# Token tiles of a two-layer mixer: the attention's gate columns joined with the retention's columns in five tiles

### Which function is being tuned?

```python
for l in range(DEPTH_2):          # 2 layers
    x = x + 0.5 * swiglu(rms_norm(x, ffn1_norm[l]), ...)
    u = rms_norm(x, mix_norm[l])                       # [256, 1024]
    (a_q, a_k, a_v, b_x, b_b, b_c,
     c_q, c_kc, c_vc, c_ks, c_vs, c_kw, c_vw, c_g,
     d_q, d_k, d_v, d_g, gate_logits) = jnp.split(u @ w_in[l], SPLIT_POINTS, axis=-1)
    y_a = swa_sink_mixer(a_q, a_k, a_v, ...)           # 8 heads of 64, 2 key heads
    y_b = short_conv_mixer(b_x, b_b, b_c, conv_w[l])
    y_c = nsa_mixer(c_q, c_kc, c_vc, c_ks, c_vs, c_kw, c_vw, c_g, ...)
    y_d = retention_mixer(d_q, d_k, d_v, d_g, ...)
...
# in nsa_mixer: c_g has 24 columns, 3 gates for each of 8 heads
gates = jax.nn.sigmoid(gate_logits.astype(jnp.float32)).astype(q.dtype)
# in retention_mixer: d_q and d_k have 256 columns each, d_v 512
q = rotary(heads(q, h), pos)
k = rotary(heads(k, h), pos) * (RET_QK_DIM ** -0.5)
```

### Which lines change?

The 24 gate columns are placed ahead of the retention's columns in `PB`, as they stand in the weights, and the 1048 columns are cut into five tiles: four of 210 columns and one of 208 (tiles 7 to 11), in place of four of 256 and one of 24. The transfers, the products and the copies follow these widths. The sigmoid of the gate columns becomes an operation of its own, in place in `PB`, and tile 11 is copied plainly. VectorE waits for its own copy of tile 9 too before it rotates the retention's heads.

```diff
--- before.py
+++ after.py
@@ -61,9 +61,13 @@
 C_A, C_BX, C_CQ, C_KC, C_KS, C_G, C_DQ, C_DV, C_DG, C_GATES = 0, 768, 2304, 2816, 3072, 3584, 3608, 4120, 4632, 5144
 
 
-PB_AQ, PB_AK, PB_AV, PB_CQ, PB_KS, PB_VS, PB_KW, PB_VW, PB_DQ, PB_DV, PB_G = (
-    0, 512, 640, 768, 1280, 1408, 1536, 1664, 1792, 2304, 2816)
-PB_W = PB_G + 24
+PB_AQ, PB_AK, PB_AV, PB_CQ, PB_KS, PB_VS, PB_KW, PB_VW, PB_G, PB_DQ, PB_DV = (
+    0, 512, 640, 768, 1280, 1408, 1536, 1664, 1792, 1816, 2328)
+PB_W = PB_DV + 512
+
+
+TOK_AT = [256 * m for m in range(7)] + [PB_G + 210 * m for m in range(5)] + [PB_W]
+TOK_W = [TOK_AT[m + 1] - TOK_AT[m] for m in range(12)]
 NORMED = 1664
 
 FB_K, FB_V, FB_CK, FB_CV, FB_U, FB_VV, FB_W = 512, 640, 768, 896, 1024, 1536, 2048
@@ -666,9 +670,11 @@
                         step(u, turns, 0)
 
                 ffn(L_FFN1, 0)
-                for i, c0 in enumerate([0, 256, 512, C_CQ, C_CQ + 256, C_KS, C_KS + 256, C_DQ, C_DQ + 256, C_DV, C_DV + 256]):
+                for i, c0 in enumerate([0, 256, 512, C_CQ, C_CQ + 256, C_KS, C_KS + 256]):
                     cols(L_TOK + i, w_in2, c0)
-                cols(L_TOK + 11, w_in2, C_G, C_G + 24)
+                for m in range(7, 12):
+                    c0 = C_G + TOK_AT[m] - PB_G
+                    cols(L_TOK + m, w_in2, c0, c0 + TOK_W[m])
                 for i, c0 in enumerate([C_BX + 256 * j for j in range(6)] + [C_KC]):
                     cols(L_FEAT + i, w_in2, c0)
                 for i in range(4):
@@ -1179,12 +1185,10 @@
                                           slot(n)[:, 256 * k:256 * k + 256], start=(k == 0), stop=(k == KC - 1))
                             if m == 1 and t == 0:
                                 rstd_rows(l * 3 + 2)
-                    elif m < 11:
+                    elif m < 12:
                         if m == RAW:
                             pe.wait_ge(zt_ready, l * KC + KC)
-                        last = tok_tile(ZT, n, 4 + m % 4, 256)
-                    elif m == 11:
-                        last = tok_tile(ZT, n, 4 + m % 4, 24)
+                        last = tok_tile(ZT, n, 4 + m % 4, TOK_W[m])
                     else:
                         for c in range(2):
                             for k in range(KC):
@@ -1643,8 +1647,10 @@
                 act.wait_ge(tile_out_v, nv + 3)
                 fn(SQ2, PB[:, :, 0:NORMED], ACT.Square, scale=HD ** -0.5).then_inc(head_squares, 1)
                 for m in (8, 10):
-                    tile(m, PB[:, :, 256 * m:256 * m + 256])
-                tile(11, PB[:, :, PB_G:PB_G + 24], ACT.Sigmoid, n=24)
+                    tile(m, PB[:, :, TOK_AT[m]:TOK_AT[m + 1]], n=TOK_W[m])
+                wait_tile(act, 7, TILE_BY, na, nv)
+                fn(PB[:, :, PB_G:PB_G + 24], PB[:, :, PB_G:PB_G + 24], ACT.Sigmoid)
+                tile(11, PB[:, :, TOK_AT[11]:TOK_AT[12]], n=TOK_W[11])
                 act.wait_ge(head_sums, l + 2)
                 tile(13, BX[:, 2:4, :])
                 tile(15, YT[:, 1, 2:4, :])
@@ -2129,7 +2135,7 @@
                             last = ts(PB[:, t, 256 * m:256 * m + 256], src[:, t], rcol[:, t:t + 1], None, ALU.mult)
                         last.then_inc(tile_out_v, 1)
                     else:
-                        copy(PB[:, :, 256 * m:256 * m + 256], bank(m)).then_inc(tile_out_v, 1)
+                        copy(PB[:, :, TOK_AT[m]:TOK_AT[m + 1]], bank(m, TOK_W[m])).then_inc(tile_out_v, 1)
                     if m == 7:
                         dve.wait_ge(head_squares, l + 2)
                         reduce(hss[:, 0:52], ZP[:, 0:TT * NORMED].rearrange("p (h d) -> p h d", d=HD), AX_X, ALU.add
@@ -2163,6 +2169,7 @@
                         own.settle()
 
                 wait_tile(dve, 8, TILE_BY, na, nv)
+                wait_tile(dve, 9, TILE_BY, na, nv)
                 rotate(PB[:, :, PB_DQ:PB_DQ + 512].rearrange("p t (h d) -> p t h d", d=HD), "rope2", 8, RTa, RTb, write2)
```

### Where does the old version spend its time?

The page is one execution under the profiler, slowest core; times in us unless marked ns, Lnnn a source line. Parts: engine busy times, 40 slices in busy tenths (PEclk is TensorE's granted clock), DMA queues, the critical chain, the costliest instruction groups (busy, mean ns, idle before and its releaser), DMA issues. The chain is left out here.

```text
span 2947.8 us, 33998 instructions
## 1 busy us (share of the span) xinstructions
PE 2695.5 (91%) x14727; PEld 2081.8 (71%) x14727; DVE 521.5 (18%) x1131; ACT 358.9 (12%) x796; POOL 70.5 (2%) x86
## 2 busy tenths in 40 slices
PE   7989888788878888999998899999999998899999
PEld 5674444344435445888887788888888886788888
DVE  1421000000000011111224311111111214411111
ACT  2320101010101011000112201000000112201000
POOL 0000000000000000000100000000000100000000
PEclk9987778877877787999998999999999998999999
DMA  9658999999999999445551243445345551244340
GB/s 361 207 221 338 428 429 428 429 428 428 429 428 429 428 429 357 155 145 173 154 182 52 72 158 129 153 147 171 129 157 173 143 188 58 75 154 143 129 157 29
DMA packets 250957, 694.29 MB, mean 236 GB/s; under 512 B 12928, under 2 KB 194544, under 8 KB 225904
## 3 DMA queue, kind: packets, MB, share of 16 engines
q1 hardware_dynamic: 248400, 688.54, 62.3%
q10 hardware_dynamic: 2464, 4.39, 0.4%
HBM read 691.85 MB, written 1.05 MB: 235 GB/s over the span
## 5 line engine op out<-in xcount | busy, mean ns | idle before, releaser
L1118 PE MATMUL banks<-ZT,ring 128*128 128x256 f32 x2816 | 624.2, 380 | 0.0
L1118 PEld LDWEIGHTS banks<-ZT,ring 128*128 128x128 f32 x2816 | 535.8, 190 | 73.5 <-issue 0.5
L1018 PE MATMUL banks<-ring,BK 128*32 128x512 f32 x2048 | 279.2, 688 | 128.0 <-DMA ring<-in_w 114.7
L1134 PE MATMUL banks<-ZP,ring 128*128 128x256 f32 x1408 | 316.9, 379 | 0.0
L1018 PEld LDWEIGHTS banks<-ring,BK 128*32 128x32 f32 x2048 | 63.9, 118 | 327.4 <-DMA ring<-in_w 184.9
L1134 PEld LDWEIGHTS banks<-ZP,ring 128*128 128x128 f32 x1408 | 267.5, 190 | 36.4
L1331 PE MATMUL banks<-ZT,ring 128*128 128x256 f32 x1024 | 238.5, 387 | 0.0
L1331 PEld LDWEIGHTS banks<-ZT,ring 128*128 128x128 f32 x1024 | 197.4, 195 | 28.0 <-issue 0.5
L2068 DVE TENSOR_TENSOR ZP<-banks,RB 128x512 f32<-128x512 f32 x88 | 60.8, 691 | 686.7 <-PE banks L1118 686.6
L1047 PE MATMUL banks<-ring,GB 128*32 128x512 f32 x992 | 148.0, 739 | 0.0
L1617 ACT ACTIVATE ZP<-ZP 128x256 f32<-128x256 f32 x88 | 36.6, 416 | 838.2 <-DVE ZP L2068 838.2
(11 more groups left out here) (344 smaller groups left out, 2055.5 us busy)
## 6 DMA issues: line engine op xcount, KB each, us to landing
ring<-in_w SPq DMA_DIRECT2D x190, 2048.0 KB, 20.5
ring<-in_w_in SPq DMA_DIRECT2D x79, 1024.0 KB, 5.2
ring<-in_ffn_w_gate SPq DMA_DIRECT2D x44, 1024.0 KB, 5.4
ring<-in_ffn_w_up SPq DMA_DIRECT2D x44, 1024.0 KB, 7.9
ring<-in_ffn_w_down SPq DMA_DIRECT2D x44, 1024.0 KB, 4.9
ring<-in_w_mod SPq DMA_DIRECT2D x24, 1024.0 KB, 11.6
ring<-in_w_branch SPq DMA_DIRECT2D x16, 1024.0 KB, 6.4
ring<-in_w_out SPq DMA_DIRECT2D x12, 1024.0 KB, 5.0
```

Source lines behind the costliest of these rows:

```text
L1018: last = mm(ps[32 * j:32 * j + 32, 4 + b, :], XE[:, k, :], slot(n)[:, 512 * b:512 * b + 512], start=(k < 4), stop=(k >= 4))
L1118: last = mm(ps[:, 4 + q % 4, 256 * w:256 * w + 256], slot(n + w)[:, 256 * k + P * (q % 2):256 * k + P * (q % 2) + P], ZT[:, k, :], start=( ...
L1134: last = mm(ps[:, c // 2, 256 * (c % 2):256 * (c % 2) + 256], slot(n + 2)[:, D * (q % 2) + P * c:D * (q % 2) + P * c + P], FH[:, q % 4, :] ...
```

### What were the times without the change?

| | before |
|---|---|
| median of three runs | 2941.45 us |
| the profiled execution, its own time | 2949.61 us |
| its span in the trace | 2947.8 us |
| TensorE matmuls busy | 2695.5 us, 91% of the span |
| TensorE weight loads busy | 2081.8 us, 71% |
| VectorE busy | 521.5 us, 18% |
| ScalarE busy | 358.9 us, 12% |
| GpSimd busy | 70.5 us, 2% |
| mean granted TensorE clock | 0.915 |

### Faster or slower?

The kernel needs nearly the same time, 0.28% less.

The changed kernel takes 2936.55 us (median of 12 runs, 2930.39 to 2939.18); the kernel before took 2944.93 us (12 runs) beside it. The ratio is 0.9972, with a 95% interval of 0.9962 to 0.9982: about 8.4 us less, and by the interval 5.3 to 11.2 us less. Ratios with an interval are worked out over all runs of both kernels; the ratio of two medians can differ from them by up to 0.0007. The profiled execution took 2936.84 us, its span is 2935.0 us.

A forecast was written before the change was run, and what follows sets the result against it. The prediction took TensorE to bound the kernel in the token tiles: 31.3 us falls to 28.35 us a layer, 5.9 us less over two, with ScalarE's additions hidden. So 2941.45 - 5.9 = 2935.5 us, between 2929 and 2943 us.

The forecast's parts named there:

- TensorE bounds this stretch, and transfers don't stand in the way: Token tiles, both layers: TensorE busy throughout at clock 1.00, DMA engines at 0.56, so TensorE savings shorten the kernel.
- A record costs the larger of a floor of about 0.11 us and about 0.845 ns a column: TensorE matmul records: price is a floor, weight load included, or the columns; the change puts none below the floor.
- The sum: 2.95 us a layer, 5.9 us in all: Five tiles a layer: 31.3 us before, 28.35 us after, so 2.95 us less, 5.9 us for two layers.
- The time: 2935.5 us: Whole kernel: 2941.45 us less 5.9 us, predicted at 2935.5 us, between 2929 and 2943 us.
- The sigmoid and the copies are hidden: ScalarE: separate sigmoid and 0.6 us copy fit in its 13.2 us wait; VectorE's rotation already has the ninth tile.
- The other side: Weight ring reads at 840-byte steps make 210-column records as slow as 256: 3.3 us more a layer, kernel 2948 us.
- The milder rival: Matmul records: floor and columns add up, so nothing is gained and the kernel stays near 2941 us; no separate chance.

### Why the prediction held, and the term that it lacked

The main cause of the 8.4 us is that the changed kernel has no run of narrow matmul records. The larger part, 5.4 us by the traces, is the floor: a record takes 0.11 us at least, which 24 columns don't fill. The rest comes with the run: many narrow records in a row let the granted clock of TensorE fall, within the run or just behind it, which cost 1.8 us in the trace before and 3.4 us in that of the kernel with the old widths put back. With all of the change kept but the widths put back to 256, 256, 256, 256 and 24, the kernel took 2942.6 us against 2942.9 us of the kernel before (ratio 1.0002, 0.9989 to 1.0015).

**TensorE bounds this stretch, and transfers don't stand in the way.** Held. TensorE was busy for all of tiles 3 to 11 in both layers, before and after, and the DMA share rose only from 0.56 to 0.65.

**A record costs the larger of a floor of about 0.11 us and about 0.845 ns a column.** Held. The forecast took this from three sizes (24, 128 and 256 columns at 0.113, 0.125 and 0.216 us). Its 0.125 us for 128 columns was a busy time over 16 records, with the modelled end of the last one in it; from start to start it is (1520.03 - 1518.23)/16 = 0.1125 us, right at the floor. A cut at 232 and 120 columns adds two sizes: 31 records of 120 columns take 3.46 us (0.112 us each), as 31 of 24 columns do, and 232 take 0.197 us by busy time; the records of 210 and 208 columns take 0.178 us in the mean. That rules out a fixed part with columns on top of it, which would have made the new cut worth nothing. With 96 further 24-column records a layer put singly between wide ones, the kernel took 20.3 us more, 0.106 us each.

That the floor is the weight load was assumed; no run changed the weights of these tiles. One place in the trace before speaks for it. There, eight records with weights of only 15 columns (the second number behind the line: 128*15), and with 64 moving columns, more than 24, start (1542.77 - 1542.23)/8 = 0.0675 us apart at a clock of 1.00 (timeline of TensorE, 1540.5 to 1544 us):

```profile
1542.23 0.61 PE L1277 MATMUL banks<-ring,vrow 128*15 128x64 f32 x8
1542.77 1.50 PE L1287 MATMUL banks<-QT 64*128 64x128 f32 x22
```

So 0.11 us is not a price of every record; it goes with weights of 128 columns. The Trainium skill, "TensorE: Matmul & The Clock Gate", section "LDWEIGHTS (loading the stationary operand)", gives the columns of the weights divided by 1.2 as the nanoseconds of a weight load; for the 128 columns here that makes an estimate of 107 ns. The trace comes near to it, with 112 ns from one narrow record to the next at a clock of 1.00.

**The sum: 2.95 us a layer, 5.9 us in all.** It was slightly too large for what it counted, and lacked a term. The forecast set 31.3 us before against 28.35 us after for the five tiles. From start to start the new ones take 28.41 us, almost what was forecast; the old ones took 31.12 us and not 31.3. The 31.3 us was a sum of busy times, with the modelled ends of the last records in it, and the 28.35 us had no such ends. So the five tiles gain 2.71 us a layer; the whole stretch of tiles 3 to 11 went from 58.75 to 56.04 us, 5.4 us in two layers. The lacking term is the clock. The forecast read 1.00 over the whole of the tiles and stopped there; in the 10 us behind them the trace before has 0.83 in the first layer. That fall made the next six tiles, untouched by the change, take 43.3 in place of 41.5 us. It came in one layer of two in the trace before, in both with the widths put back, and in no layer of four traces without a run of narrow records (four in a row at most). So it is worth 1.8 us (one layer) to 3.4 us (both), and 5.4 with it makes 7.2 to 8.8 us, where 8.4 were measured. In the kernel with 96 further narrow records spread among wide ones, its own run of 32 cost 2.8 us behind it in one layer and nothing in the other. The split into two parts is read from the traces and not from the times: the interval of the gain, 5.3 to 11.2 us, holds 5.4 alone too, and with the 32 narrow records put one by one between wide ones, which keeps the floor and takes the fall away, the ratio was 0.9990 with an interval from 0.9975 to 1.0004.

**The time: 2935.5 us, where 2936.55 were measured.** That it came within 1.1 us is partly luck. The forecast started from 2941.45 us, the median of three runs, and twelve runs gave 2944.93 us, 3.5 us more; the gain was 8.4 us and not 5.9, 2.5 us more. The two misses nearly cancel.

That a run of narrow records makes the clock fall is shown by a larger dose. With the narrow tile made four times over, 192 more records in all, the kernel took 42.5 us more, twice the floor's 21.6 us; within the run the granted clock was 0.50 (1.2 GHz) and a record took 0.213 us. As many records spread among wide ones left the clock at 1.00 in their tiles and cost 20.3 us. The Trainium skill, in the section "Wait — 56ns, not 53.3ns?" of the same page, has the distance of two matmuls at half the clock as twice that at the full one, but for a small fixed part; the narrow records here come near to that, with 0.213 against 0.112 us, 1.9 times as much.

**The sigmoid and the copies are hidden.** They are, but not by the wait that was named. The forecast pointed at the 13.2 us that ScalarE waits ahead of the copy of tile 10, and the sigmoid comes behind that copy. What hides it is the next wait, for tile 11. It was 1.59 us before, and tile 11 was narrow; the new tile 11 has 208 columns, so the wait is longer. It takes in the table load of 1.28 us and the sigmoid of 0.24 us, and 3.55 us are left. VectorE's rotation of the retention heads was not held up either: its copy of tile 9 started at 1453.93 us, and its first rotation of the heads at 1460.05 us.

**The other side: reads of the ring at steps of 840 bytes as slow as 256 columns, 2948 us.** Did not come about: 0.178 us against 0.216 us. The milder rival, that floor and columns add up and nothing is gained, fell with it.

What stays open: why the fall comes behind 32 narrow records in some layers and not in others, and how few of them would do no harm. The spans of the two profiled executions are 12.8 us apart, 4 us more than the medians; 5.7 us of it lie in the attention of the second layer, where the clock is 0.91 before and 0.94 after, with 1.4 us the other way in the first layer, and the changed kernel's own two layers differ there by 7.1 us. No cause in the change was found for that, and none is claimed.

### What carries over to other kernels?

Price a matmul by the larger of a floor, which the weights set, and its columns: with full weights in float32 a record of 24 columns costs here as much as one of 120 (0.112 us), so spread a remainder over its neighbours until no tile is below about that width, and do not care about equal widths beyond it (232 and 120 columns took 28.6 us, 210 and 208 took 28.4 us). Take the price of a record from start to start, since busy time has the modelled end of the last one in it. Look at the granted clock behind a run of narrow matmuls as well as in it, since the price may be paid by the tiles that follow. Where a remainder cannot be joined, put its matmuls between wide ones: the floor stays, but in the two layers traced the clock did not fall behind them. The time of that kernel could not be told from the one before (ratio 0.9990, 0.9975 to 1.0004).

### What did the runs show of the hardware?

- TensorE's granted clock fell to 0.50 while it was busy without a gap. In the stretch of 11.5 us inside 128 records of 24 columns, matmuls and weight loads were both busy for 11.5 us. Being busy did not keep the clock; the same 24-column records between records of 256 columns left it at 1.00.
- The narrow record at its floor gets slower with the clock, from 0.112 us at 1.00 to 0.213 us at 0.50.
- The floor is the same for 24, 120 and 128 moving columns (0.112 us) with weights of 128 columns, and is not there with weights of 15 columns (0.0675 us at 64 moving columns).
- A fall begun by 32 narrow records (3.6 us) showed up behind them: in the first layer before, the stretch that ends with them has a clock of 1.00, and the next 10 us have 0.83. It came in four of six layers traced with 32 in a row.
- Moving operands at steps of 840 bytes in SBUF (210 columns) showed no slower reads: 0.178 us for 210 columns lies on one line with 0.197 us for 232 and 0.216 us for 256.
